# Weight tiles loaded in pairs, 8 KB per partition, and a buffer of their own for the subkeys

## What was changed

Weights are stored in memory as pairs of neighbouring tiles. From the first tick on, two neighbours of the same matrix are loaded by one transfer of 1 MB, 8 KB per partition, into two neighbouring places; the transfer waits until both places have been used. The 44 weight tiles of the opening stay single. The subkey tiles get a buffer, `key_tile`, to which one initial constant makes room by moving to `xrep`. At the end there are twelve places instead of eleven.

```diff
-XW = 7
+XW = 8
...
+KEY_TILES = ("sc", "s1")
...
+def tile_loads():
+    first = sum(use(s)[2] for s in PLAN[:PLAN.index(("dots", 0))])
+    loads, n = [], 0
+    while n < len(LOADS):
+        s = LOADS[n]
+        both = n >= first and s[0] not in KEY_TILES and s[-1] % 2 == 0 and LOADS[n + 1:n + 2] == [(*s[:-1], s[-1] + 1)]
+        loads.append([n, n + 1] if both else [n])
+        n += len(loads[-1])
+    return loads
...
 def places():
...
+    spots, before, nth, freed, count, keys = [], [], [], {}, {}, 0
+    for load in TILE_LOADS:
+        s = LOADS[load[0]]
+        if s[0] in KEY_TILES:
+            choices = [("key0", "key1")] if s[0] == "sc" else [("key0",) if s[3] == 0 else ("key1",)]
+        else:
+            spots_ = range(NW + XW if load[0] >= TAIL else NW)
+            choices = [tuple(spots_[i:i + len(load)]) for i in range(0, len(spots_), len(load))]
+        spot = min(choices, key=lambda c: max(freed.get(i, -1) for i in c))
         spots.append(spot)
+        before.append(sorted({freed[i] for i in spot if i in freed}))
...
+        for i in spot:
+            freed[i] = load[-1]
...
-        small = Arena(sb("small", 1180), 0, 1180)
+        small = Arena(sb("small", 924), 0, 924)
+        key_tile = sb("key_tile", W)[:, :]
...
-        lam_in = cut(small.take(4 * DH), 4, DH)
+        lam_in = cut(xrep[:, 1, 1, 0:4 * DH], 4, DH)
...
             def load_tile():
                 nonlocal n
-                if SPOT_BEFORE[n] is not None:
-                    kind, count = FREED[SPOT_BEFORE[n]]
+                j, part = LOAD_OF[n]
+                s = LOADS[n]
+                n += 1
+                if part:
+                    return
+                for used in USED_BEFORE[j]:
+                    kind, count = FREED[used]
                     sp.wait_ge({"a": a_full, "b": b_full, "w": w_done}[kind], count)
-                elif SPOTS[n] >= NW:
-                    sp.wait_ge(uv_free, GATHERS - RING + 2 * BATCH)
-                if n == TAIL:
+                at = SPOTS[j][0]
+                if at not in ("key0", "key1") and at >= NW and at not in loaded:
+                    loaded.add(at)
+                    sp.wait_ge(uv_free, GATHERS - RING + (2 if at < NW + XW - 2 else 3) * BATCH)
+                if n == TAIL + 1:
                     sp.wait_ge(uv_full[RING - 1], 16 * (GATHERS // RING))
...
+                elif len(TILE_LOADS[j]) == 1:
+                    i = tile_index(s)
+                    src, slot = t["wt"][i // 2][:, TILE * (i % 2):TILE * (i % 2 + 1)], place(n - 1)
                 else:
-                    src, slot = t["wt"][tile_index(s)], place(n)
-                sp.dma_start(slot, src).then_inc(w_full[SPOTS[n]], 16)
-                n += 1
+                    src, slot = t["wt"][tile_index(s) // 2], whole_place(j)
+                sp.dma_start(slot, src).then_inc(w_full[at], 16)
...
-    return np.stack(out)
+    return np.stack([np.concatenate(out[i:i + 2], axis=1) for i in range(0, len(out), 2)])
```

More of the change, by code:

```diff
@@ L573 @@
 TAIL = LOADS.index(("q2r", POST[-1], 0))
-def places():
[L579 to L582, removed]
-        spots.append(spot)
[L584 to L591, removed]
+KEY_TILES = ("sc", "s1")
[8 more added lines that the diff above has]
+    return loads
+TILE_LOADS = tile_loads()
+def places():
+    spots, before, nth, freed, count, keys = [], [], [], {}, {}, 0
[7 more added lines that the diff above has]
+        spot = min(choices, key=lambda c: max(freed.get(i, -1) for i in c))
+        spots.append(spot)
+        before.append(sorted({freed[i] for i in spot if i in freed}))
+        count[spot[0]] = count.get(spot[0], 0) + 1
+        nth.append(count[spot[0]])
+        for i in spot:
+            freed[i] = load[-1]
+    return spots, before, nth
+SPOTS, USED_BEFORE, NTH = places()
+LOAD_OF = {n: (j, part) for j, load in enumerate(TILE_LOADS) for part, n in enumerate(load)}
 def row_buffer():
@@ L814, in build @@
         ld_f, ld_n, ld_p, ld_a, ld_l = sem("ld_f"), sem("ld_n"), sem("ld_p"), sem("ld_a"), sem("ld_l")
-        w_full = [sem(f"w_full{i}") for i in range(NW + XW)]
+        w_full = {i: sem(f"w_full_{i}") for i in (*range(NW + XW), "key0", "key1")}
         w_done = sem("w_done")
@@ L983, in place, with whole_place @@
         def place(n):
-            return wbuf[:, SPOTS[n], :] if SPOTS[n] < NW else wmore[:, SPOTS[n] - NW, :]
+            j, part = LOAD_OF[n]
+            at = SPOTS[j][0]
+            if at in ("key0", "key1"):
+                return key_tile if at == "key0" else key_tile[:, 2 * P:]
+            at += part
+            return wbuf[:, at, :] if at < NW else wmore[:, at - NW, :]
+        def whole_place(j):
+            at, n = SPOTS[j][0], len(TILE_LOADS[j])
+            if n == 1:
+                return place(TILE_LOADS[j][0])
+            rows = wbuf if at < NW else wmore
+            at -= 0 if at < NW else NW
+            return rows[:, at:at + n, :]
         def mixed_in(b):
@@ L1010, in _ @@
         def _(sp):
-            n = 0
+            n, loaded = 0, set()
             def load_tile():
                 nonlocal n
-                if SPOT_BEFORE[n] is not None:
-                    kind, count = FREED[SPOT_BEFORE[n]]
-                    sp.wait_ge({"a": a_full, "b": b_full, "w": w_done}[kind], count)
-                elif SPOTS[n] >= NW:
-                    sp.wait_ge(uv_free, GATHERS - RING + 2 * BATCH)
-                if n == TAIL:
+                j, part = LOAD_OF[n]
+                s = LOADS[n]
[4 more added lines that the diff above has]
+                    kind, count = FREED[used]
+                    sp.wait_ge({"a": a_full, "b": b_full, "w": w_done}[kind], count)
+                at = SPOTS[j][0]
+                if at not in ("key0", "key1") and at >= NW and at not in loaded:
+                    loaded.add(at)
+                    sp.wait_ge(uv_free, GATHERS - RING + (2 if at < NW + XW - 2 else 3) * BATCH)
+                if n == TAIL + 1:
                     sp.wait_ge(uv_full[RING - 1], 16 * (GATHERS // RING))
-                s = LOADS[n]
                 if s[0] == "sc":
-                    src, slot = t["skT"][s[2]], place(n)[:, 0:W]
+                    src, slot = t["skT"][s[2]], place(n - 1)
                 elif s[0] == "s1":
-                    src, slot = t["skT"][s[2]][:, 2 * P * s[3]:2 * P * (s[3] + 1)], place(n)[:, 0:2 * P]
-                else:
-                    src, slot = t["wt"][tile_index(s)], place(n)
-                sp.dma_start(slot, src).then_inc(w_full[SPOTS[n]], 16)
-                n += 1
+                    src, slot = t["skT"][s[2]][:, 2 * P * s[3]:2 * P * (s[3] + 1)], place(n - 1)[:, 0:2 * P]
+                elif len(TILE_LOADS[j]) == 1:
+                    i = tile_index(s)
+                    src, slot = t["wt"][i // 2][:, TILE * (i % 2):TILE * (i % 2 + 1)], place(n - 1)
+                else:
+                    src, slot = t["wt"][tile_index(s) // 2], whole_place(j)
+                sp.dma_start(slot, src).then_inc(w_full[at], 16)
             def load_x(b):
@@ L1145, in tile @@
                 n = nw[0]
-                pe.wait_ge(w_full[SPOTS[n]], 16 * NTH[n])
+                j = LOAD_OF[n][0]
+                pe.wait_ge(w_full[SPOTS[j][0]], 16 * NTH[j])
                 nw[0] += 1
```

## The program it belongs to

```python
def one_block(xb):                       # 128 tokens
    q = jnp.einsum('nd,dc->nc', xb, w_query).reshape(PEER_BLOCK, PEER_HEADS, 2, PEER_QUERY_DIM // 2)
    s = jnp.einsum('nhpc,hpkc->nhpk', q, subkeys).astype(jnp.float32)
    sv, si = lax.top_k(s, PEER_TOPK)
    ...
    u = u_table[experts]
    hid = jax.nn.gelu(jnp.einsum('nkd,nd->nk', u, xb).astype(jnp.float32), approximate=False) * gates
    return jnp.einsum('nk,nkd->nd', hid.astype(xb.dtype), v_table[experts])
...
proj = jnp.einsum('btd,dc->btc', a, w_in)             # token mixing, block 1
proj = jnp.einsum('bsd,de->bse', h, w_in[l])          # block 2
```

## The kernel as it stood

| | |
|---|---|
| time, median of three runs | 1916.65 us (1915.78 to 1917.58) |
| profiled execution, its own span | 1914.1 us |
| TensorE (PE) busy | 1492.7 us, 78% |
| VectorE (DVE) busy | 1343.6 us, 70% |
| moved by DMA | 736.11 MB, mean 385 GB/s |
| busy share of the 16 DMA engines, 40 slices | `7549999999998999999999999999999999999997` |
| chain that ended last | PE 35%, DMA 29%, DVE 23%, ACT 6%, issue 5% |
| TensorE idle before matmuls on `wbuf` until a weight tile landed | 102.4 us in 76 waits |

### Its profile

How to read it: one execution, slowest core, us unless ns; L and a number is a source line. 1 busy time by engine, 2 the same in 40 slices (tenths; PEclk the granted TensorE clock), 3 DMA queues, 4 the chain that set the end, 5 groups by cost and what they waited for, 6 DMA issues and landing times.

```text
span 1914.1 us, 27899 instructions
## 1 busy us (share of the span) xinstructions
PE 1492.7 (78%) x10478; PEld 789.4 (41%) x10478; DVE 1343.6 (70%) x3627; ACT 681.4 (36%) x1296; POOL 602.1 (31%) x530
## 2 busy tenths in 40 slices
PE   7986786667787877687468988869875667999987
PEld 7555453225454443244045434323333323444354
DVE  4347787966789899875876678997777675644443
ACT  3223433333343266132341224622223254542153
POOL 1003333433233343424433333343323342323100
PEclk9988997679898998789599988589987967999999
DMA  7549999999998999999999999999999999999997
GB/s 226 184 135 409 416 416 418 421 417 416 417 415 359 390 418 415 390 419 414 421 407 413 418 418 406 350 397 419 418 416 398 392 420 369 412 354 393 399 386 282
DMA packets 131111, 736.11 MB, mean 385 GB/s; under 512 B 15008, under 2 KB 16704, under 8 KB 65440
## 3 DMA queue, kind: packets, MB, share of 16 engines
q0 software_dynamic: 74304, 537.80, 68.9%
q1 hardware_dynamic: 56672, 196.52, 26.7%
HBM read 732.17 MB, written 2.10 MB: 384 GB/s over the span
## 4 chain that ended last, share of the span: by engine, by line
PE 35%; DMA 29%; DVE 23%; ACT 6%; issue 5%; POOL 2%; SPq 0%; DVEq 0%; POOLq 0%; ACTq 0%
DMA uv_rows<-in_peer_uv,small 21%; PE pa L1151 19%; PE pb L1151 9%; DMA wbuf<-in_wt 7%; DVE uv_rows L2356 7%; PE py L1151 7%; ACT L1618 2%; ACT area L1624 2%; POOL uv_rows L2658 2%; DVE tk L2366 1%; DVE tk L2367 1%; DVE area L2508 1%; DVE small L2343 1%; ACT small L1624 1%; DVE small L2260 0%
## 5 line engine op out<-in xcount | busy, mean ns | idle before, releaser
L2658 POOL DMA_INDIRECT uv_rows<-in_peer_uv,small x512 | 594.1, 1160 | 1191.7 <-PE py L1151 966.9
L2356 DVE CUSTOM_DVE_ANT_0 uv_rows<-uv_rows,xrep 128x1024 f32<-128x1024 f32 x512 | 614.5, 1222 | 175.8 <-DMA uv_rows<-in_peer_uv,small 173.3
L1151 PE MATMUL py<-uv_rows,tk 64*32 64x512 f32 (+1 forms) x5120 | 341.4, 617 | 290.8 <-DVE tk L2367 286.7
L1151 PE MATMUL pa<-wbuf,area 128*128 128x512 f32 (+3 forms) x1200 | 382.1, 521 | 27.4 <-DMA wbuf<-in_wt 20.9
L1624 ACT ACTIVATE small<-small 128x2 f32<-128x2 f32 (+5 forms) x338 | 73.0, 217 | 822.6 <-DVE small L2356 777.4
L1618 ACT ACT_TABLE_LOAD x254 | 325.9, 1283 | 5.5 <-DVE small L2536 1.0
L1151 PE MATMUL pa<-area,wbuf 128*128 128x256 f32 (+2 forms) x1280 | 237.3, 344 | 28.3 <-DMA wbuf<-in_wt 14.5
L1151 PEld LDWEIGHTS pa<-wbuf,area 128*128 128x128 f32 (+2 forms) x1200 | 155.7, 173 | 247.4 <-issue 201.4
L1151 PEld LDWEIGHTS py<-uv_rows,tk 64*32 64x32 f32 x5120 | 71.7, 115 | 439.7 <-DVE tk L2367 381.5
L1151 PEld LDWEIGHTS pa<-area,wbuf 128*128 128x128 f32 x1280 | 203.0, 199 | 86.3 <-issue 43.1
L1624 ACT ACTIVATE area<-pa 128x512 f32<-128x512 f32 (+8 forms) x240 | 88.5, 394 | 231.7 <-PE pa L1151 218.8
(11 more groups left out here) (289 smaller groups left out, 1238.6 us busy)
## 6 DMA issues: line engine op xcount, KB each, us to landing
wbuf<-in_wt SPq DMA_DIRECT2D x312, 512.0 KB
uv_rows<-in_wt SPq DMA_DIRECT2D x36, 512.0 KB, 9.3
uv_rows<-in_peer_uv,small POOLq DMA_INDIRECT x512
wbuf<-in_skT SPq DMA_DIRECT2D x11, 256.0 KB
h<-in_x SPq DMA_DIRECT2D x4, 512.0 KB, 11.6
an<-in_x SPq DMA_DIRECT2D x3, 512.0 KB
out<-h SPq DMA_DIRECT2D x3, 512.0 KB, 7.9
area<-in_finw SPq DMA_DIRECT2D x2, 512.0 KB, 7.7
```

The costliest lines, as they stand in the source:

```text
L1151: return nc.tensor.matmul(o, l, r, start=start, stop=stop, skip_group_check=True)
L2356: last = V.tensor_tensor_reduce(uv_rows[:, n % RING, 0:D], uv_rows[:, n % RING, 0:D], xrep[:, b % 2, tokens_of(n), :], 1.0, 0.0, ALU.mult, ...
L2658: nc.gpsimd.indirect_dma_start(uv_rows[:, n % RING, :], None, t["peer_uv"], bass.IndirectOffsetOnAxis(ap=expert_ids[:, c:c + 1].bitcast(U3 ...
```

## Expected

The prediction took the bytes and the rate at which DMA queues move them as the bound from about 144 to 1800 us. Crediting 13 of 19 us saved and nothing else, it forecast 1904 us, range 1880 to 1927.

## Timing with the edit

Run time went up by 0.57%.

| | before | after |
|---|---|---|
| time, median | 1917.12 us (four runs) | 1928.66 us (1926.72 to 1933.77, four runs) |
| ratio to before, 95% interval | | 1.0057 [1.0039, 1.0074] |
| profiled execution, its own span | 1914.1 us | 1932.0 us |
| moved by DMA, mean | 385 GB/s | 381 GB/s |
| TensorE's matmuls on `wbuf` idle until a weight tile landed | 39.5 us, 32 waits | 54.0 us, 27 waits |

The view of a tile adds the waits of TensorE's weight loads to those of its matmuls, so most stalls stand in it twice; the time that the matmuls stood still is the smaller figure. The profiled run of the kernel after is the slowest of its four, so what the traces show as lost, some 18 us, is more than the 11.5 us between the medians.

A forecast was written before the change was run, and what follows sets the result against it.

The forecast's parts named there:

- The DMA engines have no idle share left, so bytes and rate bound the kernel: From about 144 to 1800 us: DMA engines always full, so bytes and the queues' rate set the time.
- Packets of 8 KB save 19 us of DMA time, 13 us of it on the path: Paired weight loads: 304 tiles, 159 MB, take 382 us at 417 GB/s, not 401 at 397; two thirds credited.
- A pair of 8 KB packets gets half of the rate, not a third, and lands in the time of two single tiles, so coarser buffering costs nothing: Weight loads beside gathers: queues served in turn, larger packets offset a load start two tiles ahead instead of three.
- A 512 KB tile already holds up the chain for 12 to 17 us: Weight loads before the change: one tile's load delays the chain 12 to 17 us, counted against coarser buffering.
- Late in the kernel TensorE is itself full, and a faster queue gains little there: Late in the kernel: TensorE busy 39.4 of 40 us, so not all of the 19 us lies on the path.
- The way to the other side: Late and dense ticks: TensorE stands still some 0.5 us per late pair, about 1930 us; slower given 0.30.

## Afterwards

### Why the prediction was wrong

The main cause: with the weight places freed in pairs, two pairs leave TensorE too little loaded work while the next pair is on its way. A pair takes about 9 us from issue to landing beside the gathers (median 9.4 us), and in dense stretches TensorE uses up the other pair sooner. Four runs show it. With single loads put back and all the rest of the change kept, the kernel took 1920.75 us, as before (ratio 1.0003 [0.9987, 1.002]). With places still freed in pairs, but each tile moved by its own transfer of 4 KB per partition and awaited alone, it took 1930.01 us (1.0056), the whole slowdown. With a third pair of places, each pair still one transfer, it took 1914.68 us (0.9982 [0.9966, 0.9997]); the room for it was made by leaving out the second copy of the expert layer's normalized rows. With that copy left out but two pairs it took 1931.00 us (1.0051). The idle time of TensorE's matmuls until a weight tile landed goes along: 39.5 us before, 54.0 after, 4.5 with three pairs, 53.6 with the copy left out and two pairs.

The traces show the place too. From tick 64 to 72 the kernel after lost 5.7 us against the kernel before, from tick 232 to 255 3.8 us. The two other kernels with two pairs of places lost 5.3 and 4.4 us in the first stretch and 3.6 and 2.7 us in the second; the kernels with single loads and with a third pair lost at most 0.7 us in the first and nothing in the second. The jump of 3.6 us from tick 136 to 144 is no such mark: with the copy left out and two pairs it was 0.3 us, with three pairs 2.6 us.

- **"The DMA engines have no idle share left, so bytes and rate bound the kernel"**: only half right, and a first step that failed. Three stretches with a DMA share of 1.01 to 1.03 were taken for the whole, but the GB/s row of the page before has slices of 350 to 370 beside those of 420. The largest loss fell into such a gap, where the chain of the kernel before is matmul after matmul for 15 us: over these 60 us the DMA share was 0.96 and the rate 389 GB/s before, 0.93 and 366 after.
- **"Packets of 8 KB save 19 us of DMA time, 13 us of it on the path"**: the size was wrong, and this was the term that made the forecast faster. The time that the weight queue's packets took fell by some 9 us, from 26.7% of 1914.1 us to 26.0% of 1932.0 us. (The page shows 147 pairs, 294 tiles, where the sum had 304; that is a small part of it.) The rates behind the 19 us, 417 and 397 GB/s, were divided by DMA shares above 1, in which packets overlap. The rates themselves differ less: over 300 to 400 us the kernel moved 419 GB/s before and 421 after, in the stretch of weights alone 409 and 415. With six weight places and the copy left out, tiles loaded singly took 1914.38 us (0.9975) and tiles loaded in pairs 1914.68 us (0.9982), so in the kernel's time the packet is worth nothing that these runs can measure, and 13 us would have shown. The Trainium skill, "DMA: Bandwidth & Descriptors", section "Specifications", names 512 B as the least transfer for the full rate; by that rule 4 KB has nothing left to win, and the trace agrees to within 0.5% beside gathers, 419 GB/s against 421. The Trainium skill, "DMA: Bandwidth & Descriptors", section "Measured (HBM→SBUF, 128 partitions, SWDGE, issued from GpSimd)", advises transfers of 1 MiB or more for 75% of the peak; here, where SyncE issues the weight loads and several are in flight, 512 KB each did as well (ratio 0.9975 against 0.9982).
- **"A pair of 8 KB packets gets half of the rate, not a third, and lands in the time of two single tiles, so coarser buffering costs nothing"**: the step that failed outright is the last one, the cost put at nothing. The landing itself came out near: the median was 9.4 us for a pair, and two transfers of 4 KB per partition issued at the same moment needed 12.2 us until the second had landed. But both kernels were equally slow. It is not the landing alone that counts but the lead: the next load starts only when both tiles are used. At 608.97 us a pair is issued that takes 10.54 us; the other pair is used up before it lands, and the matmuls stand still for 4.0 us where the kernel before had matmul after matmul.
- **"A 512 KB tile already holds up the chain for 12 to 17 us"**: a misreading. These pieces of the chain run from issue to landing; TensorE was busy for 10.7 of 17.0, 8.6 of 12.8 and 10.9 of 12.0 us of them, and its matmuls waited for these tiles 3.2, 2.7 and 0.6 us.
- **"Late in the kernel TensorE is itself full, and a faster queue gains little there"**: right, and it should have been turned around. Where TensorE sets the pace, a wait of TensorE is lost time. The lag grew by 3.8 us from tick 232 to tick 255; there TensorE's matmuls stood idle for 9.3 us in all where it had been 5.6, 3.7 us of it for weight tiles where it had been 1.2.
- **The way to the other side**, TensorE standing still for late pairs at about 1930 us, was what happened: 1928.66 us. Its form differed: not half a microsecond in every dense tick, but 27 waits, of which nine of 2.0 to 6.0 us make up 34.6 of the 54.0 us.

The granted clock isn't the cause. It was 0.86 in the profiled run after and 0.87 before, but another run of the kernel after had 0.871 and took 1927.50 us, and with three pairs it was 0.866 in a run of 1914.53 us.

### What to carry to other kernels

Count buffering in lead, the work that is loaded when the next load starts, against the time to landing beside the other traffic; joining two transfers into one without more room halves the places that can come free one by one. A full DMA share is no promise that larger packets help: compare GB/s of stretches, not GB/s divided by a share above 1. When waits are taken away, look at which wait takes their place before the gain is counted.

### What we had not expected of the hardware

Beside the gathers, in the ticks, a transfer of 512 KB and one of 1 MB take nearly the same time from issue to landing, medians of 8.9 us (single loads) and 9.4 us (pairs). Single loads are issued with 1.6 others of their queue in flight on average, pairs with 0.6; that this is the reason is likely, but no run shows it by itself. And waits are worth very different amounts: going from two pairs to three, both with the one shared copy, took 53.6 - 4.5 = 49 us of the matmuls' waits away and gave 1931.00 - 1914.68 = 16 us (13 us when each is set against its own series of the kernel before), while VectorE's waits for gathers rose from 171.2 to 220.5 us.
